# High and low operand in one 512-column product in the second feed-forward

**Trace summary.** One profiled execution on the slowest core, in us unless ns is written; L12 is line 12 of the kernel. 1 busy time (PEld: TensorE's weight loads), 2 busy tenths in 40 slices (PEclk: granted clock), 3 DMA queues, 4 the chain that ended last, 5 costly groups with the idle time before them and its releaser, 6 DMA issues.

```text
span 1238.8 us, 23903 instructions
## 1 busy us (share of the span) xinstructions
PE 1155.4 (93%) x9694; PEld 1115.6 (90%) x9694; DVE 844.3 (68%) x1448; ACT 626.2 (51%) x1076; POOL 194.7 (16%) x202
## 2 busy tenths in 40 slices
PE   5988699898996899999999999999999999999997
PEld 4978687787995899999989999989999999999997
DVE  6768854776776686655478766889556668877653
ACT  6765353664556564444243345653445545655541
POOL 1127040200002021210032101123000001122101
PEclk9999799999998899999999999999999999999999
DMA  6433220344452565556435543445454445765571
GB/s 250 138 121 119 86 70 35 113 136 144 137 165 76 180 220 178 181 144 184 133 119 184 175 153 103 137 141 183 154 183 158 137 158 183 245 209 193 161 216 34
DMA packets 53677, 186.83 MB, mean 151 GB/s; under 512 B 6720, under 2 KB 8896, under 8 KB 53184
## 3 DMA queue, kind: packets, MB, share of 16 engines
q1 hardware_dynamic: 53008, 183.07, 45.8%
q10 hardware_dynamic: 560, 2.24, 0.5%
HBM read 184.24 MB, written 1.05 MB: 150 GB/s over the span
## 4 chain that ended last, share of the span: by engine, by line
PE 75%; DVE 14%; ACT 7%; issue 2%; DMA 1%; POOL 0%; DVEq 0%; SPq 0%; ACTq 0%; POOLq 0%
PE bank L2647 20%; PE bank L2650 20%; PE bank L2648 20%; DVE wl L2079 5%; ACT wh L1704 3%; PE bank L2664 2%; PE bank L2665 1%; PE bank L2668 1%; PE bank L2687 1%; PE bank L3009 1%; DVE zl L2186 1%; PE bank L2696 1%; DMA raw<-w_a_w_in 1%; DVE sqr L2190 1%; PE bank L2807 1%
## 5 line engine op out<-in xcount | busy, mean ns | idle before, releaser
L2079 DVE TENSOR_TENSOR wl<-raw,wh 128x1024 fp32r<-128x1024 f32 (+1 forms) x343 | 423.7, 1245 | 191.4 <-ACT wh L1704 187.4
L1704 ACT ACTIVATE wh<-raw 128x1024 fp32r<-128x1024 f32 (+1 forms) x343 | 355.1, 1044 | 262.7 <-PE bank L2650 250.2
L2647 PE MATMUL bank<-x2h,wh 128*128 128x256 f32 (+1 forms) x1464 | 417.8, 285 | 1.5 <-ACT wh L1704 1.5
L2650 PE MATMUL bank<-x2h,wl 128*128 128x256 f32 (+1 forms) x1464 | 414.5, 283 | 2.5 <-DVE wl L2079 2.4
L2648 PE MATMUL bank<-x2l,wh 128*128 128x256 f32 (+1 forms) x1464 | 413.9, 283 | 0.0
L2650 PEld LDWEIGHTS bank<-x2h,wl 128*128 128x128 f32 x1464 | 276.7, 189 | 3.5 <-DVE wl L2079 3.5
L2647 PEld LDWEIGHTS bank<-x2h,wh 128*128 128x128 f32 x1464 | 276.3, 189 | 2.4 <-ACT wh L1704 1.6
L2648 PEld LDWEIGHTS bank<-x2l,wh 128*128 128x128 f32 x1464 | 276.2, 189 | 0.3
L2647 PE MATMUL bank<-xh,wh 128*128 128x256 f32 x416 | 122.2, 294 | 0.6 <-ACT wh L1704 0.3
L2650 PE MATMUL bank<-xh,wl 128*128 128x256 f32 x416 | 118.3, 284 | 4.4 <-DVE wl L2079 4.4
L2648 PE MATMUL bank<-xl,wh 128*128 128x256 f32 x416 | 117.8, 283 | 0.0
(11 more groups left out here) (397 smaller groups left out, 1927.2 us busy)
## 6 DMA issues: line engine op xcount, KB each, us to landing
raw<-w_ffn_gate SPq DMA_DIRECT2D x44, 512.0 KB, 4.2
raw<-w_ffn_up SPq DMA_DIRECT2D x44, 512.0 KB, 4.3
raw<-w_a_w_in SPq DMA_DIRECT2D x29, 512.0 KB, 3.6
raw<-w_ffn_down SPq DMA_DIRECT2D x32, 448.0 KB, 3.4
raw<-w_w_out SPq DMA_DIRECT2D x16, 512.0 KB, 3.5
raw<-w_b_w_in SPq DMA_DIRECT2D x16, 512.0 KB, 4.6
raw<-w_ffn_down SPq DMA_DIRECT2D x16, 512.0 KB, 3.7
raw<-w_ret SPq DMA_DIRECT2D x16, 512.0 KB, 3.6
```

Source lines behind the costliest of these rows:

```text
L1704: s.activation(splits[buf][0][:, 0:nk * P], raws[n % N_RAW][:, 0:nk * P], ACT.Copy).then_inc(*w_hi.up(n))
L2079: v.tensor_tensor(lo[:, c], raws[n % N_RAW][:, c], hi[:, c].bitcast(F32), ALU.subtract).then_inc(*w_lo.up(n))
L2647: pe.matmul(ps, hi[:, c], x_hi(k), start=(k == 0), stop=False)
L2650: last = pe.matmul(ps, lo[:, c], x_hi(k), start=False, stop=(k == kt - 1))
```

**Timings so far.**

| what | value |
|---|---|
| median of three runs | 1244.39 us |
| the profiled execution's own time | 1240.6 us |
| its span | 1238.8 us |
| TensorE busy over the span | 93% |
| VectorE, ScalarE, GpSimd busy over the span | 68%, 51%, 16% |
| TensorE's share of the chain that ended last | 75% |
| granted clock, 1060 to 1220 us | 1.00 |
| TensorE busy, 1100 to 1120 us | 20.00 of 20 us |
| VectorE busy, ScalarE busy, 1100 to 1120 us | 14.56 and 10.77 us |
| low part of a hidden tile (GpSimd, 128x256), mean of one | 1199 ns |
| start of the residual add of the last down panel | 1229.88 us |

**Computes.**

```python
def swiglu(u, w_gate, w_up, w_down):
    return (jax.nn.silu(u @ w_gate) * (u @ w_up)) @ w_down
...
h = h + 0.5 * swiglu(rmsnorm(h, ffn2_norm[l]), ffn2_w_gate[l], ffn2_w_up[l], ffn2_w_down[l])
y = rmsnorm(h, final_norm)
return y[:, N_META:]
```

**Modification.** The high and low part of the operand lie in one tensor with the part as its outer index, for the input (`x2_both`) and for the hidden tiles (`hid_both`). For each block, `wh` meets both parts in one product of 512 columns that fills both halves of the bank; `wl` meets the high part in a product of 256 columns, into the first half. The bank's two halves are added when it is evicted. For gate and up panels 1 to 21, ScalarE copies the second half to a buffer, VectorE adds the first half to it, and then multiplies by the norm. Panel 0 stays as it was, in both matrices. For each down panel VectorE adds the second half to the residual in an operation of its own.

```diff
+        x2_both = sb("x2", [P, 2, 2624], dt=F32R)
+        x2_hi, x2_lo = x2_both[:, 0, :], x2_both[:, 1, :]
...
+            hid_both[n] = sb(f"hid{n}", [P, 2, FT, row], ph, F32R)
+            hid[n] = [hid_both[n][:, part, :, 0:n_tok] for part in range(2)]
...
+        HALVES = {"ffn2": lambda k: x2_both[:, :, k * S:(k + 1) * S], "hid2": lambda k: hid_both[2][:, :, k, :]}
+        halves = lambda tag, panel: tag == "ffn2" and panel > 0
...
+            def second_half(key, t, b, n, freed):
+                on.wait_ge(*used.past(n))
+                after(on, freed)
+                s.activation(tmp2[t][:, 0:S], banks[b][:, S:2 * S], ACT.Copy).then_inc(*half_copied.up(key))
...
                 elif kind == "ffn_gate":
                     n, panel, b, m, t, f_t, g, f_g_ = a
                     tables(ACT.Sigmoid)
+                    if halves(f"ffn{n}", panel):
+                        second_half(("gate", panel), t, b, m, f_t)
...
                 elif kind == "ffn_up":
                     n, panel, b, m, t, g, u, f_u_ = a
+                    if halves(f"ffn{n}", panel):
+                        second_half(("up", panel), u, b, m, f_u_)
...
+            def times_rms(out, b, n, tag, n_tok, freed=(), key=None):
                 on.wait_ge(*used.past(n))
                 on.wait_ge(*rs.past(tag))
                 after(on, freed)
+                if key:
+                    on.wait_ge(*half_copied.past(key))
+                    v.tensor_tensor(out, out, banks[b][:, 0:S], ALU.add).then_inc(*both.up(key))
+                    on.wait_ge(*both.past(key))
+                    return v.tensor_tensor(out, out, rstd[:, 0:n_tok], ALU.mult)
...
                     else:
+                        if tag == "ffn2":
+                            v.scalar_tensor_tensor(x, banks[b][:, S:2 * S], 0.5, x, ALU.mult, ALU.add).then_inc(
+                                *both.up(("down", panel)))
+                            on.wait_ge(*both.past(("down", panel)))
                         v.scalar_tensor_tensor(x, banks[b][:, 0:n_tok], 0.5, x, ALU.mult, ALU.add).then_inc(
                             *f_res.up((tag, panel)))
...
+                    for k in range(k0, k0 + nk) if src in HALVES else ():
+                        c = slice((k - k0) * P, (k - k0 + 1) * P)
+                        on.wait_ge(*ready.past((tag, k)))
+                        two = banks[b][:, :].rearrange("p (a t) -> p a t", a=2)
+                        if k < kt - 1:
+                            pe.matmul(two, hi[:, c], HALVES[src](k), start=(k == 0), stop=False)
+                        on.wait_ge(*w_lo.past(n))
+                        last = pe.matmul(ps, lo[:, c], x_hi(k), start=False, stop=False)
+                        if k == kt - 1:
+                            last = pe.matmul(two, hi[:, c], HALVES[src](k), start=False, stop=True)
```

More of the change, by code:

```diff
@@ L380, in build @@
         sb("before_x2", [P, 48])
-        x2_hi, x2_lo = (sb(n, [P, 2624], dt=F32R) for n in ("x2h", "x2l"))
+        x2_both = sb("x2", [P, 2, 2624], dt=F32R)
+        x2_hi, x2_lo = x2_both[:, 0, :], x2_both[:, 1, :]
         rows = lambda buf, at, row, n: buf[:, at:at + KT * row].rearrange("p (k t) -> p k t", k=KT)[:, :, 0:n]
@@ L386, in build @@
         tmp2 = [sb(f"tmp2{i}", [P, T]) for i in range(7)]
-        hid = {}
+        hid, hid_both = {}, {}
         for n in (1, 2):
@@ L391, in build @@
             n_tok, row = FFN_TOK[n], {1: 320, 2: 256}[n]
-            hid[n] = [sb(f"h{part}{n}", [P, FT, row], ph, F32R)[:, :, 0:n_tok] for part in "hl"]
+            hid_both[n] = sb(f"hid{n}", [P, 2, FT, row], ph, F32R)
+            hid[n] = [hid_both[n][:, part, :, 0:n_tok] for part in range(2)]
             sb(f"after_hid{n}", [P, {1: 80, 2: 80}[n]], ph)
@@ L532, in build @@
         d_exp, d_pt, d_sq = steps_of("dif_by_scalar", "exp", "pt", "sq")
+        half_copied, both = signal("second_half"), signal("halves_added")
         f_g, f_s, f_u, f_gs, f_x, f_hi, f_lo, f_res = (signal(n) for n in (
@@ L2064, in vector_program @@
             on = Lane(v)
-            def times_rms(out, b, n, tag, n_tok, freed=()):
+            def times_rms(out, b, n, tag, n_tok, freed=(), key=None):
                 on.wait_ge(*used.past(n))
@@ L2408, in vector_program @@
                     n, panel, b, m, t, f_t, g, f_g_ = a
-                    times_rms(tmp2[t][:, 0:FFN_TOK[n]], b, m, f"ffn{n}", FFN_TOK[n], f_t).then_inc(*f_g.up((n, panel)))
+                    times_rms(tmp2[t][:, 0:FFN_TOK[n]], b, m, f"ffn{n}", FFN_TOK[n], f_t,
+                              halves(f"ffn{n}", panel) and ("gate", panel)).then_inc(*f_g.up((n, panel)))
                 elif kind == "ffn_up":
@@ L2413, in vector_program @@
                     gate = tmp2[t][:, c]
-                    times_rms(tmp2[u][:, c], b, m, f"ffn{n}", FFN_TOK[n], f_u_).then_inc(*f_u.up((n, panel)))
+                    times_rms(tmp2[u][:, c], b, m, f"ffn{n}", FFN_TOK[n], f_u_,
+                              halves(f"ffn{n}", panel) and ("up", panel)).then_inc(*f_u.up((n, panel)))
                     on.wait_ge(*f_s.past((n, panel)))
@@ L2643, in tensor_program @@
                     after(on, freed)
-                    for k in range(k0, k0 + nk):
+                    for k in range(k0, k0 + nk) if src in HALVES else ():
[8 more added lines that the diff above has]
+                            last = pe.matmul(two, hi[:, c], HALVES[src](k), start=False, stop=True)
+                    for k in range(k0, k0 + nk) if src not in HALVES else ():
                         c = slice((k - k0) * P, (k - k0 + 1) * P)
```

**Estimate beforehand.** The eviction replaces TensorE as the limit at 6.1 us a pair; the last low part comes near 1195, 51.6 us of down products and a 0.45 us add follow, together about 17 us more: 1260 us, range 1249 to 1268.

**Effect.** Run time went up by 1.8%.

The changed kernel takes 1267.12 us (median of four runs, 1264.75 to 1267.96) against 1243.68 us of the kernel before on the same chip (1242.52 to 1245.1): 23.4 us more, a ratio of 1.0185 with a 95% interval of 1.0168 to 1.0201.

The account below looks back on a forecast made before the run.

Parts of the forecast that it names:

- The limit moves from TensorE to the eviction: Second feed-forward, gate and up panels: eviction on ScalarE and VectorE becomes the limit, 6.1 us a pair against TensorE's 5.33.
- 6.1 us for a pair of gate and up panels: One round through ScalarE and VectorE in the eviction: 3.42 us for the up panel and 2.65 for the gate panel.
- The low part of the last hidden tile: End of the gate and up eviction: 1064.44 plus 21 times 6.1 is 1193, the low part following near 1195.
- The down products behind it: Down panels on TensorE: 155 of 176 steps left at 0.333 us, 51.6 us, ending near 1246.5 instead of shortly before 1229.88.
- The first term: Down products on TensorE: each step was claimed to take 0.333 us.
- fixed part: Each 256-column TensorE product: by estimate some 6.6 ns of 113.3 are fixed, the columns taking 106.7.
- 3.4 us of gain: TensorE, second feed-forward: fixed part removed from 336 gate and up products and 176 down products, about 3.4 us.
- The second add at the last down panel: VectorE at the end of the down products: the last panel's second add brings 0.45 us more.

**Why the direction was right and the size short.**

The forecast was 1260 us (1249 to 1268), slower by some 16 us; the kernel came out at 1267.12, slower by 23.4. Point by point:

- The limit moves from TensorE to the eviction (the work on a finished bank): right, and this is the main cause. The new copy stands in ScalarE's order behind the split of a coming weight panel; VectorE's add waits for the copy; the sigmoid or the hidden copy on ScalarE waits for VectorE; and the next split stands behind those. Forecast 6.1 us for a pair of gate and up panels, measured 6.12 (the add at 1077.54 and its like at 1083.66), against 5.44 before. With the same instructions and only the copies moved ahead of the splits, the pair fell to 5.63 us and the kernel to 1.0053 times the time before, from 1.0185: the place of the copy is worth 1.3%, some 16 of the 23.4 us, the waits and the half-clock stretch that it brings included. With the old three products but the new eviction the pair stayed at 6.13 us and the kernel at 1.015 times, so the wide product is not what sets this pace.
- The low part of the last hidden tile was forecast near 1195 us. It ended at 1198.58, or 1194.1 once the 4.47 us are taken off by which the second feed-forward began later in that profile. Right.
- The down products behind it, 155 of the 176 blocks of the down matrix, were forecast at 51.6 us. They took 57.75, from 1198.58 to the residual add of the last down panel at 1256.33. This is the step that failed, in two terms: the price of a joined block, and the clock.
- The first term: a joined block was to save the fixed part of one product, 0.333 us instead of 0.340. The estimate took 106.7 ns for 256 columns and called the rest of the 113.3 between two products a cost per instruction. No run shows such a fixed part. The joined block measured 0.3525 us, above even the old 0.340: over 155 blocks 3.0 us more than forecast. The 3.4 us of gain that were expected on TensorE are a loss of 512 x 0.0125 = 6.4 us. In the changed kernel most of it hides behind the slower eviction (357 of the 512 blocks run ahead of the last hidden tile); with the copies moved ahead it is nearly all of what remains, 6.4 plus 0.46 for the last add, for 7.0 measured from the first weight splits of the second feed-forward to the end of the span. With the down products alone joined it is 176 x 0.0125 + 0.46 = 2.7, and 2.7 were measured in that stretch, whether the product read one piece or two; the timed runs alone (1.0018 times the time before, 0.9999 to 1.0037 and 0.9998 to 1.0038) do not show it.
- The second term was left out: the clock. TensorE idled 4.82 and 4.05 us for the low parts of the last two hidden tiles, the granted clock went from 1.00 to 0.50 (from 2.4 to 1.2 GHz), and stayed there until about 1204.5. The last block of the first down panel took 0.81 us and the eight after it 0.64 instead of 0.3525: 0.46 + 2.3 = 2.8 us, by these rows; no run took the clock away alone. The Trainium skill, "TensorE: Matmul & The Clock Gate", section "Part 1: The HAM clock gate", says that the throttled state is the default and activity releases it; the trace agrees: 0.50 after the idle, 1.00 only after products had run again.
- The second add at the last down panel: forecast 0.45, measured 0.46 (1256.33 to 1256.79). Right.

3.0 and 2.8 us make up 5.8 of the 6.1 us by which the down products were underestimated. That is the greater part of the 7.1 us between the forecast 1260 and the measured 1267.12. The time lies just inside the upper end of the range, 1268.

**What to carry to other kernels.**

Where two engines pass a tile back and forth and each walks a fixed order, do not add up their busy time: follow one tile through both orders and see whether the thread returns to where it began. Here both engines had idle time in every round and still set the pace, and moving one copy a place forward in the order gave back two thirds of the loss. And price a wider instruction from a row of that width if there is one; a "fixed part" taken from one width is a guess about the others, and a stall that ends just ahead of a dense stretch is paid for in clock as well.

**What the runs showed of the hardware that was not expected.**

A product of 512 columns takes twice what one of 256 takes beside it. In the changed kernel the joined product and the next one are 235 and 117.5 ns apart (the pair 0.3525), so nothing is saved by joining. The Trainium skill, "TensorE: Matmul & The Clock Gate", section "Back-to-back issue gap", gives columns / 2.4 + 2.5 ns for the isolated gap at full clock, from which 215.8 ns for 512 columns and 109.2 for 256 are estimates, and about 131 ns for 512 columns in a stream of weight loads and products; the fp32r products here agree with none of these, at 235 and at 113.3 or 117.5.

And the same product of 256 columns has two speeds at the same granted clock of 1.00. Timeline of TensorE in the kernel before, just ahead of the small sums for the norm (1054.3 to 1055.4) and just behind them, and the two windows with their clock:

```profile
1051.11 0.28 PE L2664 MATMUL bank<-x2h,wh 128*128 128x256 f32 x1
...
1053.93 0.28 PE L2664 MATMUL bank<-x2h,wh 128*128 128x256 f32 x1
...
1055.94 0.28 PE L2647 MATMUL bank<-x2h,wh 128*128 128x256 f32 x1
...
1056.96 0.28 PE L2647 MATMUL bank<-x2h,wh 128*128 128x256 f32 x1
```

```profile
1050.00:1052.00 2.00, 2.00 (x19) 2.00 (x19) 1.40 (x4) 1.42 (x3) 0.00 (x0) 1.00 0.58 225
...
1056.00:1058.00 2.00, 2.00 (x20) 2.00 (x20) 1.00 (x1) 0.86 (x1) 0.00 (x0) 1.00 0.91 307
```

24 products in 2.82 us are 117.5 ns each, 9 in 1.02 us are 113.3. With three products and the new eviction the gate and up panels ran mostly at 113.3 and the down panels, behind the stretch at half clock, at 118. Nor does the program's text choose: of a row of products that stands ahead of the second feed-forward and that the change leaves as it was, 24 take 2.83 us in the kernel before (from 655.04 us) and 2.72 us in the kernel with three products and the new eviction (from 659.05 us), both at a granted clock of 1.00. So the slower speed is not the joined product's alone, but the joined blocks ran at 0.3525 on average wherever the clock was 1.00, three times 117.5: with the down products alone joined, the 24 products just ahead stood 113.3 ns apart, and the first eight joined blocks, which follow without a break, took 2.82 us. That the product's two pieces are not the reason was shown; what chooses between the two speeds stays open, and no run here was made for it.
